# Modulation rows turned by transposes, the last gate unit and two modulation chunks moved, in a one-core decoder step

## What was changed

Three things. The turn of a modulation row is a transpose of each 128 by 128 piece in place of a matmul with a selecting matrix of nine columns; VectorE then sums the four partial rows. The last gate unit (15) is taken out of the attention's step 13, put behind the turned outputs, and given bank 4; the split of projection half H_PAB+3 moves with it on ScalarE and VectorE. The modulation chunks ADA1 and ADA1+1 go from before and behind the turned outputs to behind the first and the second projection head, with their turn behind the fourth.

```diff
+    GATE_BANK = (0, 1) * 7 + (0, 4)
...
         pe.wait_ge(ada_row, i + 1)
         for hh in range(4):
-            mm = nc.tensor.matmul(psum[:, ADA_BANK[i], 9 * hh:9 * hh + 9], rowbuf[:, i % 2, 128 * hh:128 * hh + 128],
-                                  cst[:, C_ADA:C_ADA + 9], start=True, stop=True, skip_group_check=True)
+            mm = nc.tensor.transpose(psum[:, ADA_BANK[i], 128 * hh:128 * hh + 128], rowbuf[:, i % 2, 128 * hh:128 * hh + 128], ident)
...
         def gate(g):
-            pe.wait_ge(acc_free[g % 2], 10 + g // 2)
-            unit_mm(pe, H_GATE + g, (H_GATE + g) % SPLIT, g % 2)
+            if g < 15:
+                pe.wait_ge(acc_free[g % 2], 10 + g // 2)
+            unit_mm(pe, H_GATE + g, (H_GATE + g) % SPLIT, GATE_BANK[g])
...
         for s in range(1, 16):
-            if s + 2 < 16:
+            if s + 2 < 15:
                 gate(s + 2)
...
-        ada_ring(pe, ADA1)
         pe.wait_ge(o_ready, N_UNITS)
         outputs_turn(1)
-        ada_ring(pe, ADA1 + 1)
+        gate(15)
...
                 if n < 2:
-                    pe.wait_ge(acc_free[n], 18)
+                    pe.wait_ge(acc_free[n], 18 - n)
...
-            if h == 0:
-                ada_turn(pe, 10)
+            if h < 2:
+                ada_ring(pe, ADA1 + h)
+        ada_turn(pe, 10)
...
# ScalarE: s loop up to gate 14, then
-        ada_rows(10)
+        gate_copy(15)
+        hi_static(act, H_PAB + 3)
+        act.wait_ge(acc_free[1], 18)
         sigmoids(14, 18)
         for h in range(4):
             hi_static(act, H_PAB + h + AHEAD)
+            if h == 3:
+                ada_rows(10)
...
# VectorE: s loop up to gate 14 (no split of H_PAB+3 there), then
-            V.tensor_tensor(mod[:, 4 * j:4 * j + 4, :], psum[:, ADA_BANK[i], 0:36].rearrange("p (h c) -> p h c", h=4),
+            by_group = psum[:, ADA_BANK[i], :].rearrange("p (h k c) -> p h c k", h=4, k=4)[:, :, 0:9, :]
+            link(V.tensor_reduce(mod_t[:, 0:4, :], by_group, mybir.AxisListType.X, ALU.add))
+            V.tensor_tensor(mod[:, 4 * j:4 * j + 4, :], mod_t[:, 0:4, :],
                             lnp[:, 4 * j:4 * j + 4].unsqueeze(2).broadcast_to([128, 4, 9]), ALU.add).then_inc(ada_mod, 1)
...
                 V.tensor_tensor(dst, psum[:, PAB_BANK[m], 0:TOK], gate, ALU.mult).then_inc(gated_ready, 1)
+            if h == 0:
+                lo_static(dve, H_PAB + 3)
             lo_static(dve, H_PAB + h + AHEAD)
-            if h == 1:
-                ada_add(10)
...
         dve.wait_ge(x_scaled, 1)
+        ada_add(10)
         for m in range(KT):
```

More of the change, by code:

```diff
@@ L1318, in gate_copy @@
                 act.wait_ge(tok_turned, 16)
-            nc.scalar.activation(qkvg[:, gate_slot(g), :], psum[:, g % 2, 0:TOK], ACT.Copy).then_inc(acc_free[g % 2], 1)
+            nc.scalar.activation(qkvg[:, gate_slot(g), :], psum[:, GATE_BANK[g], 0:TOK], ACT.Copy).then_inc(acc_free[g % 2], 1)
         for i in range(16):
@@ L1376, in _ @@
         act.wait_ge(acc_free[0], 18)
-        act.wait_ge(acc_free[1], 18)
+        act.wait_ge(acc_free[1], 17)
         sigmoids(22, 24)
```

## The computation

```python
def _trunk_layer(x, c, pos, mixer, w_ada, b_ada, w_in, w_pa, w_pb, w_o, ...):
    mod = (jax.nn.silu(c) @ w_ada + b_ada).reshape(B, 6, 1, D_MODEL)
    sh1, sc1, g1, sh2, sc2, g2 = [mod[:, i] for i in range(6)]
    h = x * (1 + sc1) + sh1
    qa, ka, va, qb, kb, vb, ga, gb = jnp.split(h @ w_in, W_IN_SPLITS, axis=-1)
    ...                                             # rotary, two attention branches -> oa, ob
    merged = (jax.nn.sigmoid(ga) * (oa.reshape(B, S, DSA_OUT) @ w_pa)
              + jax.nn.sigmoid(gb) * (ob.reshape(B, S, MOBA_WIDTH) @ w_pb))
    x = _layer_norm(ALPHA * x + g1 * (merged @ w_o), ln1_g, ln1_b)
    h2 = x * (1 + sc2) + sh2
    up, gt = jnp.split(h2 @ w_up, 2, axis=-1)
    f = (jax.nn.silu(gt) * up) @ w_down
    x = _layer_norm(ALPHA * x + g2 * f, ln2_g, ln2_b)
```

## Baseline

| what | value |
|---|---|
| median of 3 runs | 536.59 us (533.93 to 541.74) |
| the profiled execution: its own time | 535.2 us |
| its span | 533.6 us |
| TensorE busy (matmul) | 509.0 us, 95% |
| VectorE busy | 290.9 us, 55% |
| ScalarE busy | 223.0 us, 42% |
| GpSimd busy | 92.5 us, 17% |

### Its profile

The page is one execution under the profiler, slowest core; times in us unless marked ns, Lnnn a source line. Parts: engine busy times, 40 slices in busy tenths (PEclk is TensorE's granted clock), DMA queues, the critical chain, the costliest instruction groups (busy, mean ns, idle before and its releaser), DMA issues.

```text
span 533.6 us, 9997 instructions
## 1 busy us (share of the span) xinstructions
PE 509.0 (95%) x3898; PEld 463.0 (87%) x3898; DVE 290.9 (55%) x552; ACT 223.0 (42%) x370; POOL 92.5 (17%) x137
## 2 busy tenths in 40 slices
PE   3989999998999999999999799999999999999997
PEld 1579889897768998986898599999999999999996
DVE  0256676765544544446876867553655444366344
ACT  1144443323435554457435464473544443343312
POOL 2000121124910000000333508650011100000000
PEclk9999999999999999999999889999999999999999
DMA  8999996396797740755443716689977754365102
GB/s 276 400 409 379 389 344 238 94 378 219 253 357 223 228 140 2 214 186 186 130 158 107 253 37 219 181 309 319 328 254 245 260 164 162 115 222 172 39 1 90
DMA packets 81341, 115.80 MB, mean 217 GB/s; under 512 B 3785, under 2 KB 59273, under 8 KB 80788
## 3 DMA queue, kind: packets, MB, share of 16 engines
q1 hardware_dynamic: 79476, 102.76, 56.8%
q0 software_dynamic: 1824, 12.47, 6.3%
HBM read 111.94 MB, written 13.57 MB: 235 GB/s over the span
## 4 chain that ended last, share of the span: by engine, by line
PE 78%; DMA 10%; DVE 4%; ACT 3%; SPq 2%; issue 2%; POOL 0%; ACTq 0%; DVEq 0%; POOLq 0%
PE psum L739 21%; PE psum L741 20%; PE psum L740 20%; DMA raw<-in_w_in 4%; DMA raw<-in_w_up 3%; PE psum L760 3%; PE psum L889 2%; PE psum L1009 2%; PE psum L962 1%; DMA kvin<-in_cache_kv_b 1%; ACT w_hi L497 1%; DMA ada_s<-in_w_ada 1%; PE psum L774 1%; PE psum L995 1%; PE psum L953 1%
## 5 line engine op out<-in xcount | busy, mean ns | idle before, releaser
L739 PE MATMUL psum<-act_hi,w_hi 128*128 128x288 f32 x736 | 222.9, 303 | 6.7 <-DVE act_lo L1819 2.9
L502 DVE TENSOR_TENSOR w_lo<-raw,w_hi 128x1024 fp32r<-128x1024 f32 (+1 forms) x120 | 147.1, 1228 | 146.3 <-ACT w_hi L497 146.0
L740 PE MATMUL psum<-act_lo,w_hi 128*128 128x288 f32 x736 | 218.2, 297 | 0.0
L741 PE MATMUL psum<-act_hi,w_lo 128*128 128x288 f32 x736 | 217.6, 296 | 0.0
L497 ACT ACTIVATE w_hi<-raw 128x1024 fp32r<-128x1024 f32 (+1 forms) x120 | 124.5, 1040 | 112.7 <-PE psum L741 88.3
L739 PEld LDWEIGHTS psum<-act_hi,w_hi 128*128 128x128 f32 x736 | 139.2, 189 | 20.3 <-issue 13.4
L741 PEld LDWEIGHTS psum<-act_hi,w_lo 128*128 128x128 f32 x736 | 139.6, 190 | 0.0
L740 PEld LDWEIGHTS psum<-act_lo,w_hi 128*128 128x128 f32 x736 | 139.4, 189 | 0.1
L739 PE MATMUL psum<-f_hi,w_hi 128*128 128x288 f32 x176 | 52.4, 298 | 0.6 <-DVE f_t L1856 0.6
L740 PE MATMUL psum<-f_lo,w_hi 128*128 128x288 f32 x176 | 51.9, 295 | 0.0
L741 PE MATMUL psum<-f_hi,w_lo 128*128 128x288 f32 x176 | 51.8, 294 | 0.0
(11 more groups left out here) (207 smaller groups left out, 566.1 us busy)
## 6 DMA issues: line engine op xcount, KB each, us to landing
raw<-in_w_up SPq DMA_DIRECT2D x22, 1024.0 KB, 5.8
ada_s<-in_w_ada SPq DMA_DIRECT2D x20, 1024.0 KB, 10.4
raw<-in_w_in SPq DMA_DIRECT2D x17, 1024.0 KB, 8.5
raw<-in_w_down SPq DMA_DIRECT2D x10, 1024.0 KB, 5.0
out<-in_cache_kv_a POOLq DMA_DIRECT2D x16, 504.0 KB, 7.2
raw<-in_w_ada SPq DMA_DIRECT2D x4, 1024.0 KB, 6.5
raw<-in_w_o SPq DMA_DIRECT2D x4, 1024.0 KB, 5.1
raw<-in_w_in SPq DMA_DIRECT2D x4, 768.0 KB, 13.0
```

The lines of the kernel that those rows point to most:

```text
L502: nc.vector.tensor_tensor(part(w_lo, slot4, by_rows), raw_half(rslot, hh, by_rows), part(w_hi, slot4, by_rows).bitcast(F32), ALU.subtract) ...
L739: nc.tensor.matmul(out, hi_l, hi_r, start=start, stop=False, skip_group_check=True)
L740: nc.tensor.matmul(out, hi_l, lo_r, start=False, stop=False, skip_group_check=True)
L741: return nc.tensor.matmul(out, lo_l, hi_r, start=False, stop=stop, skip_group_check=True)
```

## Measured

The edit cost 1.2% of the run time.

The changed kernel takes 543.86 us (median of 4 runs, 541.62 to 547.19) against 536.53 us of the kernel before (4 runs). The ratio is 1.0123, 95% interval 1.0071 to 1.0176: 7.3 us slower by the medians, clear of noise, and within 2%. The profiled execution has a span of 541.3 us. The ratios and their intervals are worked out over the single executions, without those of a slower state that some executions show, so a ratio is not exactly the quotient of two medians.

The account below looks back on a forecast made before the run. The prediction took TensorE, busy for 95% of the span, to bound the kernel. 5.7 us lost at the third head less 2.5 us from cheaper turns gave +3.2 us, about 540 us, range 535 to 545.

Parts of the forecast that it names:

- The late load: First output-projection load: issued behind the late split near 254.9 instead of 241.51, needs 5.1 us, its own split done at 262.3.
- the late third head: Third projection head: waits for VectorE's second-head products, which begin near 262.8 instead of 257.06; 5.7 us lost, no later slack.
- the cheaper turns: Modulation-row turns: four transposes replace eight passes; eleven of twelve in a busy TensorE queue, about 0.25 us each, 2.5 us less.
- The hole of step 13: End of the attention: softmax waits the gate unit covered open instead, first projection head stays at about 249.8 as before.
- The rival named in the prediction: Merge and output projection: later loads queue, three waits of 4 to 5 us, 549 us; slower by over 2%, chance 0.07.

## Looking back

### Why the prediction was right in direction and short in size

**The main cause.** The forecast was 540 us, 3.2 us slower, in a range of 535 to 545; the kernel took 543.86 us, 7.3 us slower. The change moved the split of the last projection half behind the products of the first projection head. That split is what frees the ring slot for the first output-projection load, so the load was issued at 254.4 us and not at 241.5. VectorE stood before and in the split of these late weights when it should have made the gate products on whose banks TensorE's third head waits, and TensorE stood still for 4.25 us. With the gate unit back in its old place, this late split alone moved the kernel from 534.0 to 541.3 us. With the gate unit where the change put it, splitting early into a place of its own brought 543.9 down to 537.9 us.

**The late load: right to half a microsecond.** The prediction had the load issued near 254.9, landed 5.1 us later, its split done at 262.3 and the third head starting near 262.8. The trace has 254.41, 5.12 us, the product behind the split at 261.79 and the head at 262.38. That head started 5.3 us later than before. The wait itself is 4.25 of them; the rest is the modulation chunk that now stands between the second head and the third.

**Where the sum fell short.** It was 5.7 us for the late third head less 2.5 us for the cheaper turns. But the 5.3 us measured at the third head, and the 5.7 us forecast, are counted from the absolute times of the kernel before, and most of the turns lie ahead of that point: in this trace their gain was already used up there, and there was nothing left to subtract. Behind the third head came two losses without a term, 1.7 us in the third and fourth heads and 1.6 us at the turn behind them; 1.0 us was made good by the first product with `w_up`, and 0.2 us more was lost by the end. But for rounding, that adds up to the 7.7 us between the two traces.

**The price of a wait: mis-sized.** The term "5.7 us lost" took the late start as the whole price. Behind the wait TensorE ran at the lower clock: a set of three passes took 0.72 us instead of 0.40 until about 267.3. The 20 passes up to there took 4.9 us where the full clock takes 2.7, so 2.2 us more; against that, 0.5 us that the kernel before lost ahead of the fourth head is gone. The third and fourth heads took 8.7 us, from 262.38 to 271.05, against 7.0 before, from 257.06 to 264.08; that is 1.7 us net that the sum had no term for. The effect of the late split by itself was 5.9 to 7.3 us.

This behaviour the Trainium skill describes in "TensorE: Matmul & The Clock Gate", section "What's actually happening": the clock has two states, 1.2 GHz after idleness and 2.4 GHz after sustained work. The trace agrees: the granted clock was 1.00 in the windows from 240 to 260, averaged 0.56 and 0.59 in the two from 260 to 268 behind the wait, and was 1.00 again after.

**The hole of step 13: seen, but its price was missing.** The prediction said that the softmax waits would open where the gate unit had been, and that the first head would still start at about 249.8 as before. It started at 249.40, and that agreement is partly luck. TensorE's queue had come to step 12 2.0 us ahead, and two chunks of modulation products, about 1.0 us each, no longer stood in front of the head. With the gate unit in its old place the head would have started near 245.6 (an estimate from these numbers and the 249.68 of before), so the hole cost some 3.8 us in this trace, which the prediction didn't price; the lead that paid for half of it was counted again in the "2.5 us less" for the turns. The waits were 1.65 and 0.61 us, followed by a window at a clock of 0.57. With the split early, moving the gate unit out of step 13 took the kernel from 534.0 to 537.9 us, and with the split late from 541.3 to 543.9 us; the intervals overlap in both pairs, while the two waits, and a clock of 0.57 to 0.59 in a window behind them, are in both traces with the moved unit, and neither trace with the unit in step 13 has them in that step.

**The turn's wait behind the fourth head: not foreseen.** The turn of the late modulation row now stands between the fourth head and the output projection, and TensorE waited 1.69 us for its row copy, because ScalarE makes it behind a split that waits for that very head. Before, TensorE waited 0.55 us there, for a gate product. No run puts this turn back by itself, so its price stands on the traces: from the end of the fourth head to the output projection 2.3 us, against 0.7 before. About 1.0 us of the 8.5 us lag at the start of the output projection was made good by the first product with `w_up`; 0.58 us of that are the two waits of 0.26 and 0.32 us in the output projection of before, which are gone.

**The turns: a gain on the engine, not clear in the time.** The prediction counted 0.25 us a turn, 2.5 us in all, by setting 0.87 us from the chain of waits against 0.61 us from the timeline, which counts a group of matmuls to the end of its last. Both in the chain, a turn in the queue went from 0.79 to 0.44 us, and in the changed kernel the queue stood 2.0 us ahead by step 12. The kernel before with the turns alone changed took 536.3 us against 536.9, an interval of 0.9949 to 1.0029, which holds both no gain and the forecast one; its profiled execution, the fastest of ten, was 2.1 us shorter than that of the kernel before. One thing that goes against the gain is visible: the first products wait for the first weights in any case, the earlier turns only lengthen TensorE's idle time there from 1.66 to 3.17 us, and the clock fell somewhere between 28 and 36 us in all five kernels with transposes, and not in the kernel before. These five run the same program up to step 12, yet start that step at 232.4, 232.5, 235.1, 236.0 and 237.9 us (234.5 before), each in a single execution; the last two are those whose clock stayed lowest from 32 to 36 us (0.61 and 0.63). So the 2.0 us are a lead of two of five executions. Whether the idle time or the transposes bring the clock down was not tried. The Trainium skill, "TensorE: Matmul & The Clock Gate", section "Part 4: PE-mode transpose", says that a transpose doesn't count as busy time for the clock in the way that a matmul does; no run here separates that.

**The rival named in the prediction**, a chain of three such waits through the output projection and 549 us, didn't happen: there was one wait of 4.25 us, and the later loads went out from 254.4 on without one more.

**The chunks among the heads** cost nothing that shows: with the gate unit and its split back in step 13, and chunks and turns as changed, the kernel took 534.0 us (0.9916 to 0.9986 of before), the fastest of all. Its trace isn't free of a hole either: with no chunk around the turned outputs the clock averaged 0.75 and 0.83 in the windows from 248 to 256 us. The same dip stands in the traces of two other kernels with the chunks moved, the one with the unit in step 13 and the split late (0.58 from 248 to 252) and the one with the split in a place of its own (0.77 and 0.81 from 248 to 256), but not in that of the changed kernel. How much of the gain to 534.0 us is due to the chunks and how much to the turns stays open, as this interval and that of the turns alone overlap.

### What to carry to other kernels

When a unit of work moves in a ring of buffers, follow its slot as well: which split or copy waits for it, which load that releases, and who stands in line behind that load on the in-order engines. Price a long wait of TensorE together with the work that may follow it at the lower clock: here 4.25 us of wait brought 20 passes that took 2.2 us longer. And subtract a gain only once: if it lies ahead of the point from which the loss is counted, the loss has used it up. Take a gain of 2 us from many executions and not from one trace: single executions of a program that is the same up to there stood up to 5.5 us apart by the middle of the kernel. And a filler in a stage of waits has a value that no busy share shows: here 3.2 us of matmuls between two softmax steps hid 2.3 us of waits, and with them the clock stood at 1.00 there.

### What the runs showed of the hardware

- The granted clock fell behind idle stretches that look short: 1.65 and 0.61 us one shortly after the other with a few matmuls between (0.57 in the window behind them), and 3.17 us at the start, where a wait of 1.66 us in the kernel before left it at 1.00. The length of the wait alone doesn't tell: a wait of 1.08 us ahead of the turned outputs of the attention was followed by windows at 0.75, 0.58 and 0.77 in three kernels, and by 1.00 in the kernel before (1.07 us) and in the changed one (1.08 us).
- Four transposes of 128 by 128 in float32 take 0.44 us in a full queue, four matmuls with the same data and nine columns 0.79 us. The rows record two passes for each of these and one for each transpose (x8 against x4).
- A VectorE reduction from PSUM of 144 elements a partition to 36 took 0.31 us, and the add behind it 0.20 us.
